# Half of the odd layer's last gate tile moved behind the first two score steps of attention

### What does this kernel compute?

```python
p = xn @ w_in
q, ckv, qi, ki, wi, z = _split(p, ODD_SPLITS)
...
logits = jnp.einsum('bqhd,bqkhd->bqhk', qb, ksel).astype(jnp.float32) * (C_HEAD_DIM ** -0.5)
...
probs = jax.nn.softmax(logits, axis=-1).astype(v.dtype)
return jnp.einsum('bqhk,bqkhd->bqhd', probs, vsel)
...
return x + (out * jax.nn.silu(z)) @ w_out
```

### What does the change do?

The last gate tile gets bank 7. Its first four blocks (12 products) stay behind the seventh tile, after a wait until all value rows have left bank 7; its other four blocks come behind score steps 0 and 1. VectorE evicts it at step 2. ScalarE applies its Silu at step 31. The probabilities of steps s with s % 4 of 0 or 1 move to other memory, since the projection's activations, where they lay, are still read.

```diff
@@ class Dense
-                 between=None, evict_first=False, lead=0, trail=None, second=True, scale_at=0):
+                 between=None, evict_first=False, lead=0, trail=None, trail_from=0, trail_free=None, second=True, scale_at=0):
+        self.trail_from, self.trail_free = trail_from, trail_free
@@ def trail_pe(self, pe)
         pe.wait_ge(k.sig("weights_low").sem, CREDIT + c + 1)
-        self.products(pe, c, 0, 0, self.tiles - 1, range(self.sizes[0])).then_inc(k.sig("tile_summed").sem, 1)
+        self.products(pe, c, 0, 0, self.tiles - 1, range(self.trail_from, self.sizes[0])).then_inc(k.sig("tile_summed").sem, 1)
@@ def on_pe(self, pe)
                 if self.trails(c - self.first):
+                    if self.trail_from:
+                        pe.wait_ge(k.sig("weights_low").sem, CREDIT + c + 1)
+                        self.trail_free(pe)
+                        self.products(pe, c, 0, 0, self.tiles - 1, range(self.trail_from))
                     continue
@@ class ValueRows
+    def all_kept(self, pe):
+        pe.wait_ge(self.kept.sem, self.kept.at(2 * QT))
@@ def odd(self)
+                values = ValueRows(self, vF, vt, latent, o_uv.done())
...
                 o_z = Dense(self, "o_z", xh, xl, silu,
-                            beside=(ValueRows(self, vF, vt, latent, o_uv.done()), other_scales,
+                            beside=(values, other_scales,
...
-                                                    4: [(2, 3)], 5: [(2, 3)]}, 6)))
+                                                    4: [(2, 3)], 5: [(2, 3)]}, 6)),
+                            trail=7, trail_from=4, trail_free=values.all_kept)
...
-                    lambda m: zT[:, m, :], lambda m: o_hi[:, m, :], lambda m: o_lo[:, m, :], self.in_streams(0, stat),
-                    before=o_z, table=0, bias=bias, times=lambda m: zT[:, m, :], mask=lambda t, nk: mask[:, t, 0:nk],
+                    lambda m: zT[:, m, :], lambda m: o_hi[:, m, :], lambda m: o_lo[:, m, :], self.in_streams(0, stat, [flat(self.xtmp), self.squares[:, :]]),
+                    before=o_z, trail_act=31, table=0, bias=bias, times=lambda m: zT[:, m, :], mask=lambda t, nk: mask[:, t, 0:nk],
```

### What does the profiler show before the change?

How to read it: one execution, slowest core, us unless ns; L and a number is a source line. 1 busy time by engine, 2 the same in 40 slices (tenths; PEclk the granted TensorE clock), 3 DMA queues, 4 the chain that set the end, 5 groups by cost and what they waited for, 6 DMA issues and landing times.

```text
span 2006.9 us, 25300 instructions
## 1 busy us (share of the span) xinstructions
PE 1967.3 (98%) x9736; PEld 1513.2 (75%) x9736; DVE 1062.5 (53%) x2013; ACT 769.5 (38%) x1399; POOL 307.1 (15%) x393
## 2 busy tenths in 40 slices
PE   8999999999999999999999999999999999999998
PEld 6877778888757568757888888877666788888886
DVE  3667644444589765485544443343588654444332
ACT  3343433433334554473322222232567432222222
POOL 0550000001000651051000000030155310000000
PEclk9999999999999999999999999999999999999999
DMA  7552324443322213212333333355100133333322
GB/s 174 152 165 67 102 88 147 137 147 92 89 63 78 70 44 94 88 50 82 94 93 94 93 93 90 97 156 176 43 2 2 43 96 94 95 94 95 95 87 71
DMA packets 316782, 187.15 MB, mean 93 GB/s; under 512 B 33519, under 2 KB 297199, under 8 KB 316406
## 3 DMA queue, kind: packets, MB, share of 16 engines
q1 hardware_dynamic: 310254, 168.62, 29.8%
q10 hardware_dynamic: 6408, 16.91, 2.2%
HBM read 183.27 MB, written 17.96 MB: 100 GB/s over the span
## 4 chain that ended last, share of the span: by engine, by line
PE 89%; DVE 5%; ACT 3%; issue 1%; DMA 1%; POOL 0%; ACTq 0%; DVEq 0%; SPq 0%
PE banks L278 23%; PE banks L280 22%; PE banks L279 22%; PE banks L1880 3%; PE banks L1849 3%; PE banks L1863 2%; PE banks L377 2%; PE banks L378 2%; PE banks L379 2%; PE banks L856 1%; PE banks L864 1%; PE banks L954 1%; DVE prob L1917 1%; DMA cmp_w<-in_b_cmp_w 1%; PE banks L1307 1%
## 5 line engine op out<-in xcount | busy, mean ns | idle before, releaser
L278 PE MATMUL banks<-xs,wlo 128*128 128x512 f32 x1336 | 539.5, 404 | 0.4 <-DVE wlo L2225 0.4
L280 PE MATMUL banks<-xs,whi 128*128 128x512 f32 x1336 | 528.7, 396 | 0.0
L279 PE MATMUL banks<-xs,whi 128*128 128x512 f32 x1336 | 528.6, 396 | 0.0
L2225 DVE TENSOR_TENSOR wlo<-raw,whi 128x1024 fp32r<-128x1024 f32 (+1 forms) x283 | 359.5, 1271 | 311.5 <-ACT whi L2216 311.2
L2216 ACT ACTIVATE whi<-raw 128x1024 fp32r<-128x1024 f32 (+1 forms) x283 | 293.5, 1039 | 230.5 <-PE banks L280 161.3
L278 PEld LDWEIGHTS banks<-xs,wlo 128*128 128x128 f32 x1336 | 251.3, 188 | 70.0 <-issue 10.6
L279 PEld LDWEIGHTS banks<-xs,whi 128*128 128x128 f32 x1336 | 251.4, 188 | 61.8 <-issue 3.3
L280 PEld LDWEIGHTS banks<-xs,whi 128*128 128x128 f32 x1336 | 251.2, 188 | 60.3
L483 POOL TENSOR_TENSOR squares<-squares,x_tmp 128x512 f32<-128x512 f32 x35 | 46.8, 1338 | 733.1 <-ACT x_tmp L475 733.1
L278 PE MATMUL banks<-a_hi,wlo 128*128 128x512 f32 x352 | 139.9, 398 | 0.0
L280 PE MATMUL banks<-a_hi,whi 128*128 128x512 f32 x352 | 139.5, 396 | 0.0
(11 more groups left out here) (370 smaller groups left out, 2859.2 us busy)
## 6 DMA issues: line engine op xcount, KB each, us to landing
raw<-in_ffn_w_gu SPq DMA_DIRECT2D x88, 512.0 KB, 3.8
raw<-in_e_w_in SPq DMA_DIRECT2D x56, 512.0 KB, 4.1
raw<-in_ffn_w_down SPq DMA_DIRECT2D x32, 512.0 KB, 4.1
s_skew<-s_bias ACTq DMA_DIRECT2D x6, 2560.0 KB
raw<-in_o_w_in SPq DMA_DIRECT2D x21, 512.0 KB, 4.1
raw<-in_e_w_out SPq DMA_DIRECT2D x16, 512.0 KB, 4.2
raw<-in_b_w_in SPq DMA_DIRECT2D x15, 512.0 KB, 4.1
raw<-in_ffn_w_down SPq DMA_DIRECT2D x16, 384.0 KB, 3.4
```

The source lines that it names most:

```text
L278: nc.tensor.matmul(out, k.wlo[:, chunk.slot, at, :], self.x_hi(kt), start=first, stop=False)
L279: nc.tensor.matmul(out, k.whi[:, chunk.slot, at, :], self.x_lo(kt), start=False, stop=False)
L280: ins = nc.tensor.matmul(out, k.whi[:, chunk.slot, at, :], self.x_hi(kt), start=False, stop=last)
L2225: self.nc.vector.tensor_tensor(self.wlo[:, chunk.slot, 0:chunk.blocks, :], self.raw[:, chunk.slot, 0:chunk.blocks, :], hi.bitcast(F32), AL ...
```

### How long did it take before?

| | |
|---|---|
| median of 3 runs | 2009.42 us (2007.65 to 2011.66) |
| profiled execution | 2008.66 us, span 2006.9 us |
| TensorE busy | 1967.3 us (98%) |
| VectorE busy | 1062.5 us (53%) |
| ScalarE busy | 769.5 us (38%) |
| GpSimd busy | 307.1 us (15%) |
| the chain that ended last | TensorE 89%, VectorE 5%, ScalarE 3% |

### What was predicted before the run?

TensorE (98% busy) was taken to bound the kernel: 3.25 us of waits plus 0.92 us of transposes make 4.2 us, less about 0.3 and 0.3 us, leaving about 3.6 us; forecast 2005.8 us, range 2004.2 to 2008.0.

### Did it help?

The kernel needs nearly the same time, 0.25% less.

The changed kernel takes 2002.81 us (median of 8 runs, 2001.12 to 2005.51), against 2007.86 us for the kernel before in the same rounds: ratio 0.9975, 95% interval 0.9966 to 0.9985, so 5.05 us less (3.0 to 6.8). In the profiled execution the span is 2000.6 us, TensorE is busy 1965.4 us of it.

What follows compares the result with a forecast made beforehand.

Steps and rivals of the forecast that it cites:

- the two waits: Gate-projection-to-attention hand-over: TensorE's 1.13 us for logits and 2.12 us for GpSimd's division, 3.25 us, would go.
- the attention loop behind: After the hand-over: the loop is TensorE's own, so it keeps the about 3.6 us gained.
- the late Silu: Attention's last step: Silu with table load, about 1.9 us before ScalarE's copy of turned probabilities, costs nothing.
- The 5.5 us of slack: Attention's end: slack before the reader of ScalarE's copy starts, less the copy's 0.57 us, covers the late Silu.
- the clock term: Eight transposes behind the pause take 1.94 us against 1.02 us a pair later; 0.92 us to be had.
- the 0.6 us taken off: Hand-over: about 0.3 us for one more products-scores switch, 0.3 us for VectorE's gate-tile eviction just ahead of the fifth score.
- The likeliest case: Whole kernel: time within 0.2% of the kernel before, chance 0.57; faster by over 0.2% had 0.40.
- The strongest way to the other side: Early chain bound by VectorE and GpSimd: waits merely move, the Silu's 1.9 us are paid, about 2011.3 us; no own chance.

### Why the prediction missed, and what it had right

The main cause: half of the last gate tile's products, 12 x 0.233 = 2.8 us of work, now run where TensorE used to wait 3.25 us for the first attention probabilities; and with these waits filled, the mean granted clock of TensorE over the timed runs is higher, by estimate worth another 2.2 to 3.4 us. The first part is 2.80 us of the hand-over, the stretch from the last work on the scales of the queries and keys to the first products of probabilities and values: with all 24 products put back ahead of the scores and the rest of the change kept, it took 17.21 us at full clock, against 14.41 us, and the kernel took 2007.86 us, ratio 1.0001 to the kernel before. The second part is of about the same size: with all 24 products ahead of the scores and 12 products of no use in the waits the kernel took 2004.83 us, ratio 0.9984, 3.2 us less (1.4 to 5.2), at a mean clock of 0.9973 against 0.9959 without them. That this clock is won at the hand-over is likely and not shown: there the clock was full in all three profiles with the waits filled, and fell in four of the five with a wait of 1.79 us or more left, but two kernels that kept one such wait had a mean clock as high (0.9972 and 0.9974).

Right: that the two waits would be filled, but for 0.38 us. The wait of 1.13 us ahead of the third score step went, and that of 2.12 us ahead of the transposes fell to 0.38 us. That the attention loop behind keeps the gain held too: the hand-over and the later time marks of the chain moved by nearly the same amount (the first products with the values from 675.57 to 671.06, the last ones at the loop's end from 748.20 to 743.65). Right also that the late Silu costs nothing: its 1.28 us table load and 0.63 us hold the copy up, and the copy's reader came 3.5 us after it. (The 5.5 us of slack had the copy's 0.57 us taken off already; taking it off again, as the prediction words it, would change nothing.)

Wrong: the clock term of the sum. The prediction put the pause's cost in clock at 0.92 us, by which eight transposes ran longer in the one profile it had. Over the hand-over that same slow stretch cost 18.49 - 17.21 = 1.28 us; in a second profile of the unchanged kernel, with the same waits, a longer one cost 19.89 - 17.21 = 2.68 us; and with the products put back ahead of the scores, waits of the same length cost no clock in the one profile taken. Over all timed runs the mean clock rose from 0.9962 or 0.9963 to 0.9979 or 0.9974, by estimate worth 2.2 to 3.4 us. The eight slow transposes of one execution were read as what the clock costs in all of them.

Wrong also, in the waits: 12 products of 0.233 us cannot fill 3.25 us, which the sum took whole, and the 0.6 us taken off for one more switch between products and scores and for VectorE's eviction of the gate tile were too much. Against the kernel with all products ahead of the scores the waits shrank by 3.26 - 0.38 = 2.88 us and the hand-over by 2.80, so the switch cost about 0.08 us, and the fifth score did not wait for the eviction. The two slips nearly cancel, 3.25 - 0.6 = 2.65 us forecast and 2.80 measured, and that is luck.

Wrong in the base: the prediction was set off from 2009.42 us, a median of three runs. In the rounds with the change the kernel before took 2007.86 us, 1.56 us less, and in 48 later runs 2008.19 and 2008.44. Of the 3.0 us between 2005.8 and 2002.81, the base is 1.56 and the gain (3.6 forecast, 5.05 measured) 1.45: 0.15 in the waits and, if all that goes beyond the hand-over's 2.80 us is clock, 1.3 in the clock term. The 3.6 us lie inside the interval of the measured gain, 3.0 to 6.8 us, so the timing alone does not tell the two gains apart; the larger clock term rests on the profiles and the mean clocks. The range of 2004.2 to 2008.0 allowed too little for the base: single runs of the kernel before alone spread from 2004.08 to 2012.14 us. The likeliest case was put within 0.2%; it came out at 0.25%.

The strongest way to the other side, a chain bound by VectorE and GpSimd with the waits only moved, did not show: the chain from the end of the first scores to the transposes is as long as before (4.84 us), it just starts earlier.

Open: in which runs, and how often, the clock falls. Executions with waits alike had 0.91, 0.83 and 1.00 over the same 19 us. The Trainium skill, "TensorE: Matmul & The Clock Gate", section "What's actually happening", says that the reduced clock is the default, that activity releases it, and that one kernel can meet more or fewer slow matmuls at its start from run to run. In the middle of this kernel these three readings also differ from run to run. The Trainium skill, "TensorE: Matmul & The Clock Gate", section "A second HAM failure mode: psum-queue depth-cycling", tells of a kernel in which short idle times between groups of matmuls came often enough to make the clock swing between its two levels. The trace of the kernel before agrees in kind, with two waits of 1.13 and 2.12 us and 0.91, while the same waits at a clock of 1.00 in one execution show that they do not always bring it down.

Open too: how much of the gain is TensorE's shorter idle time for the compression weights near 1350 us. It was 1.7 and 2.0 us in two profiles of the changed kernel, 4.9 and 2.4 in two of the kernel before, 4.5 with all products ahead of the scores, 5.4 with the whole tile behind them, 1.8 with a quarter behind and 1.6 with spare work in the waits. The kernel before shows that it comes and goes; that it is no shorter with the change is not shown.

### What carries over to other kernels?

Where TensorE waits for the first results of a new stage, look for work of the stage before that is needed late, and keep just as much of it back as the wait is long, and no more: a quarter tile left 1.79 us of waiting, the whole tile brought a new one of 2.57 us ahead of the scores, half left 0.38 us. (The traces show this; the intervals of the three times overlap.) When a pause of TensorE goes, count the clock with it, over the whole stretch up to full speed and over several runs, not from the one instruction group that a profile shows slow. Take the base of a forecast from many runs, and let its range allow for their scatter: here single runs of the kernel before lay up to 8.1 us apart, and the gain was 5.05 us.

### What did the runs show of the hardware that was not expected?

Work that nobody uses made the kernel faster: 12 matmuls into a spare bank, in waits of 3.26 us, brought it to 2004.83 us, against 2008.44 us for the kernel before in the same rounds and 2007.86 us without them in others. And with the same waits TensorE ran at full clock in one execution (with all products ahead of the scores and the rest of the change kept), at 0.91 and at 0.83 in two of the kernel before, over the same 19 us; among the 25 runs of the kernel before in the first group, the 4 with a mean clock of 0.995 took 2010.71 to 2011.86 us, the 7 with 0.997 or 0.998 took 2004.59 to 2009.28 us.
